# Experts of a mixture taken in an order computed on chip: large and small in turn

**Profile.** The page is one execution under the profiler, slowest core; times in us unless marked ns, Lnnn a source line. Parts: engine busy times, 40 slices in busy tenths (PEclk is TensorE's granted clock), DMA queues, the critical chain, the costliest instruction groups (busy, mean ns, idle before and its releaser), DMA issues.

```text
span 2264.4 us, 26410 instructions
## 1 busy us (share of the span) xinstructions
PE 1973.0 (87%) x10467; PEld 1295.5 (57%) x10468; DVE 809.3 (36%) x1220; ACT 622.9 (28%) x970; POOL 17.8 (1%) x24
## 2 busy tenths in 40 slices
PE   5999999988999999699997877778777776999796
PEld 3757678876777778676797222222222223665585
DVE  2157643443222233556655000000000002654685
ACT  3225332323222123434343100000000002553573
POOL 0000000000000000000000000000000000000000
PEclk7999999998999999899997999999999998999898
DMA  7740003323455442230062899999999998776593
GB/s 293 269 163 20 1 1 112 111 76 112 149 186 186 149 149 86 77 102 11 20 200 80 332 405 409 405 409 405 410 405 410 405 410 302 259 246 212 210 374 131
DMA packets 177938, 492.05 MB, mean 217 GB/s; under 512 B 8706, under 2 KB 70568, under 8 KB 171688
## 3 DMA queue, kind: packets, MB, share of 16 engines
q1 hardware_dynamic: 175792, 488.14, 57.8%
q10 hardware_dynamic: 2040, 2.41, 0.3%
HBM read 489.48 MB, written 1.05 MB: 217 GB/s over the span
## 4 chain that ended last, share of the span: by engine, by line
PE 67%; DMA 25%; DVE 4%; ACT 2%; issue 2%; SPq 0%; DVEq 0%; ACTq 0%
DMA ring<-in_moe_w 23%; PE ps L963 7%; PE ps L874 5%; PE ps L982 5%; PE ps L1012 4%; PE ps L850 4%; PE ps L853 4%; PE ps L854 4%; PE ps L762 3%; PE ps L801 2%; PE ps L802 2%; PE ps L800 2%; PE ps L741 2%; PE ps L750 2%; PE ps L648 2%
## 5 line engine op out<-in xcount | busy, mean ns | idle before, releaser
L982 PE MATMUL ps<-ring,R_mem 128*64 128x512 f32 (+3 forms) x2048 | 355.3, 505 | 85.3 <-DMA ring<-in_moe_w 82.2
L982 PEld LDWEIGHTS ps<-ring,R_mem 128*64 128x64 f32 (+1 forms) x2048 | 111.2, 131 | 313.8 <-DMA ring<-in_moe_w 171.0
L1812 DVE TENSOR_TENSOR e_parts<-ring,e_parts 128x2048 fp32r<-128x2048 f32 x84 | 192.0, 2291 | 91.2 <-ACT e_parts L1341 90.9
L1023 PE MATMUL ps<-ring 128*64 128x512 f32 (+1 forms) x896 | 178.1, 551 | 45.6 <-DMA ring<-in_moe_w 40.3
L1830 DVE TENSOR_TENSOR R_mem<-R_mem,ps 128x512 f32<-128x512 f32 (+2 forms) x28 | 16.4, 587 | 536.1 <-PE ps L982 536.1
L1341 ACT ACTIVATE e_parts<-ring 128x2048 fp32r<-128x2048 f32 x84 | 160.5, 1915 | 139.0 <-PE ps L982 59.1
L963 PE MATMUL ps<-e_parts,he_parts 128*128 128x512 f32 x672 | 168.3, 406 | 22.3 <-DVE e_parts L1812 22.3
L963 PEld LDWEIGHTS ps<-e_parts,he_parts 128*128 128x128 f32 x672 | 127.4, 193 | 58.4 <-DVE e_parts L1812 24.8
L850 PE MATMUL ps<-hT_hi,ffw_hi 128*128 128x512 f32 x352 | 140.7, 400 | 9.3 <-DMA ring<-in_dense_w 5.7
L1023 PEld LDWEIGHTS ps<-ring 128*64 128x64 f32 (+1 forms) x896 | 47.5, 129 | 168.8 <-issue 88.3
L853 PE MATMUL ps<-hT_lo,ffw_hi 128*128 128x512 f32 x352 | 139.6, 396 | 0.0
(11 more groups left out here) (269 smaller groups left out, 3110.5 us busy)
## 6 DMA issues: line engine op xcount, KB each, us to landing
ring<-in_moe_w SPq DMA_DIRECT2D x336, 1024.0 KB, 13.2
ring<-in_w_ada SPq DMA_DIRECT2D x48, 1024.0 KB, 7.1
ring<-in_dense_w SPq DMA_DIRECT2D x33, 1024.0 KB, 10.1
ring<-in_w_in SPq DMA_DIRECT2D x22, 1024.0 KB, 7.8
ring<-in_w_out SPq DMA_DIRECT2D x8, 1024.0 KB, 6.6
ring<-in_w_o_mla SPq DMA_DIRECT2D x8, 512.0 KB, 3.6
ring<-in_w_o_gqa SPq DMA_DIRECT2D x8, 512.0 KB, 4.6
ring<-in_w_in SPq DMA_DIRECT2D x4, 768.0 KB, 7.8
```

Source lines behind the costliest of these rows:

```text
L982: mm = pe.matmul(ps[v.width * c:v.width * c + v.width, v.up_t[m] + half, at:at + wide], hTe[:, k, v.at:v.at + v.width], w[:, kk * cols + c ...
L1023: mm = pe.matmul(ps[v.width * cc:v.width * cc + v.width, v.y_t_bank, 0:n], gT_t(i)[:, v.width * c:v.width * c + v.width], w[:, at + cc * n ...
L1812: dve.tensor_tensor(e_parts[:, j % 3, 1, :], ring[x_slot(j)][:, 0:2048], e_parts[:, j % 3, 0, :], ALU.subtract).then_inc(sem("x_lo"), 1)
```

**Starting point.**

| | us |
|---|---|
| median of 3 runs | 2262.09 (2261.99 to 2264.83) |
| the profiled execution's own time | 2266.16 |
| its span in the profile | 2264.4 |
| first matmul of expert 0 | at 1249.64 |
| PE busy in the span | 1973.0 (87%) |
| granted PE clock, mean | 0.961 of full |
| `in_moe_w` loads | 336 of 1 MB, median 13.2 from issue to landing |

**Computes.**

```python
def moe_swiglu(h, router, w1, w3, w2):
    logits = (h @ router).astype(jnp.float32)
    top_val, top_idx = lax.top_k(logits, TOP_K)              # TOP_K = 2, N_EXPERTS = 8
    top_w = jax.nn.softmax(top_val, axis=-1)
    combine = jnp.sum(jax.nn.one_hot(top_idx, N_EXPERTS, dtype=jnp.float32) * top_w[..., None],
                      axis=-2).astype(h.dtype)
    y = jnp.zeros_like(h)
    for e in range(N_EXPERTS):
        y = y + combine[..., e:e + 1] * swiglu(h, w1[e], w3[e], w2[e])
    return y
```

**Patch.** After the routing, VectorE ranks experts 1 to 7 by token count (ties to the lower index) and writes an int32 row `order`: the largest, the smallest, the second largest, the second smallest and so on. Expert 0 stays first. Each engine's loop now counts turns and reads `order[turn]` from SBUF into a register, which picks the token count and body, the weights to load, the gathered tokens and the combine weights. Semaphore counts go by the turn. SyncE issues expert 0's 42 loads and waits for `order` before the others.

```diff
@@ experts(eng, name, body)
-                e = nc.snap(at, min_val=0, max_val=NE - 1)
+                turn = nc.snap(at, min_val=0, max_val=NE - 1)
+                e = eng.value_load(order[0:1, bass.ds(turn, 1)], min_val=0, max_val=NE - 1)
                 count = eng.value_load(cnt[0:1, bass.ds(e, 1)], min_val=0, max_val=LAT)
...
-                    body(e, Tiling(*tiling))
+                    body(turn, e, Tiling(*tiling))
+                    eng.wait_ge(sem("order_ready"), 1)
@@ sync
-            with sp.Fori(0, NE) as e:
-                for j, (s, m, q) in enumerate(XSLABS):
...
+            for j in range(NX):
+                expert_slab(0, 0, j)
+            sp.wait_ge(sem("order_ready"), 1)
+            with sp.Fori(1, NE) as turn:
+                e = sp.value_load(order[0:1, bass.ds(turn, 1)], min_val=0, max_val=NE - 1)
+                for j in range(NX):
+                    expert_slab(turn, e, j)
@@ gpsimd
+            pool.wait_ge(sem("order_ready"), 1)
+            with pool.Fori(1, NE) as turn:
+                e = pool.value_load(order[0:1, bass.ds(turn, 1)], min_val=0, max_val=NE - 1)
                 at = pool.value_load(first[0:1, bass.ds(e, 1)], min_val=0, max_val=2 * LAT)
-                pool.wait_ge(slab_used, e * NX + (n_slabs - NX + XLAST[LAST_S, "w3"] + 1))
+                pool.wait_ge(slab_used, turn * NX + (n_slabs - NX + XLAST[LAST_S, "w3"] + 1))
                 pool.tensor_copy(hTe[:, :, :], hAll[:, :, bass.ds(at, LAT)]).then_inc(sem("hTe_ready"), 1)
@@ vector, expert
-                        ins = dve.tensor_scalar(C_oh(n)[:, t, :], slots, pos_g[:, at // G, t, bass.ds(e, 1)],
-                                                wgt[:, t, bass.ds(e, 1)], ALU.is_equal, ALU.mult)
+                        ins = dve.tensor_scalar(C_oh(n)[:, t, :], slots, pos_g[:, at // G, t, bass.ds(which, 1)],
+                                                wgt[:, t, bass.ds(which, 1)], ALU.is_equal, ALU.mult)
@@ vector, before its expert loop
+            then(dve.tensor_tensor(a3, other, own, ALU.is_gt))
+            then(dve.tensor_tensor(b3, other, own, ALU.is_equal))
+            then(dve.tensor_tensor(b3, b3, lower[:, others, others], ALU.mult))
+            then(dve.tensor_tensor(a3, a3, b3, ALU.add))
+            then(dve.tensor_reduce(turn_a, a3, AX.X, ALU.add))
+            dve.tensor_scalar(turn_b, turn_a, -2.0, float(2 * n), ALU.mult, ALU.add)
+            then(dve.tensor_scalar(cmp_b[:, 0, 32:32 + n], turn_a, 2.0, 1.0, ALU.mult, ALU.add))
+            then(dve.tensor_tensor(turn_a, cmp_b[:, 0, 32:32 + n], turn_b, ALU.min))
...
+            then(dve.tensor_reduce(turn_b, a3, AX.X, ALU.add))
+            dve.tensor_copy(order[:, others], turn_b).then_inc(sem("order_ready"), 1)
+            dve.wait_ge(sem("order_ready"), 1)
             dve.wait_ge(sem("hAll_a"), KD // 2)
             experts(dve, "dve", expert)
```

More of the change, by code:

```diff
@@ L341, in build @@
         cntf = sb("cntf", [P, NE])
+        order = sb("order", [P, NE], I32)
         offf = sb("offf", [P, NE])
@@ L482, in _, with expert_slab @@
             w2 = a["moe_w2"][0].rearrange("e (f p) n -> p (e f) n", p=P)
-            with sp.Fori(0, NE) as e:
-                for j, (s, m, q) in enumerate(XSLABS):
[L485 to L492, removed]
+            def expert_slab(turn, e, j):
+                s, m, q = XSLABS[j]
+                sp.wait_ge(slab_used, turn * NX + (n_slabs + j - RING + 1))
+                if m == "w2":
+                    src = w2[:, bass.ds(e * FET + (XS_AT[s] // P + 2 * q), 2), :]
+                else:
+                    nk = 2048 // XS[s]
+                    src = (w1 if m == "w1" else w3)[:, bass.ds(e * KD + nk * q, nk), XS_AT[s]:XS_AT[s] + XS[s]]
+                dst = ring[x_slot(j)][:, 0:2048].rearrange("p (k n) -> p k n", k=src.shape[1])
+                sp.dma_start(dst, src).then_inc(loaded[x_slot(j)], 16)
+            for j in range(NX):
[5 more added lines that the diff above has]
+                    expert_slab(turn, e, j)
             for t in range(2):
@@ L530, in _ @@
             pool.wait_ge(sem("first_ready"), 1)
-            with pool.Fori(1, NE) as e:
+            pool.wait_ge(sem("order_ready"), 1)
+            with pool.Fori(1, NE) as turn:
+                e = pool.value_load(order[0:1, bass.ds(turn, 1)], min_val=0, max_val=NE - 1)
                 at = pool.value_load(first[0:1, bass.ds(e, 1)], min_val=0, max_val=2 * LAT)
-                pool.wait_ge(slab_used, e * NX + (n_slabs - NX + XLAST[LAST_S, "w3"] + 1))
+                pool.wait_ge(slab_used, turn * NX + (n_slabs - NX + XLAST[LAST_S, "w3"] + 1))
                 pool.tensor_copy(hTe[:, :, :], hAll[:, :, bass.ds(at, LAT)]).then_inc(sem("hTe_ready"), 1)
@@ L915, in _, with expert @@
             pe.wait_ge(sem("hAll_v"), KD // 2)
-            def expert(e, v):
+            def expert(e, which, v):
                 used = pe.snap(e * NX)
@@ L1757, in _ @@
             dve.tensor_copy(cntf[:, :], ps[:, 3, 2 * NE:3 * NE])
+            dve.tensor_copy(order[:, 0:1], iota[:, 0:1])
             then(dve.tensor_copy(pos[:, :, :], ps[:, 3, 0:2 * NE].rearrange("p (t e) -> p t e", t=2)))
@@ L1881, in _ @@
             then(dve.tensor_tensor(wgt[:, :, 0:NE], ex[:, :, :], bc(dinv[:, :].unsqueeze(2), [P, 2, NE]), ALU.mult))
+            others = slice(1, NE)
+            n = NE - 1
+            a3 = cmp_a[:, 0, 0:n * n].rearrange("p (e j) -> p e j", e=n)
+            b3 = cmp_a[:, 1, 0:n * n].rearrange("p (e j) -> p e j", e=n)
+            turn_a, turn_b = cmp_b[:, 0, 0:n], cmp_b[:, 1, 0:n]
+            other = bc(cntf[:, others].unsqueeze(1), [P, n, n])
+            own = bc(cntf[:, others].unsqueeze(2), [P, n, n])
+            then(dve.tensor_tensor(a3, other, own, ALU.is_gt))
[6 more added lines that the diff above has]
+            then(dve.tensor_tensor(turn_a, cmp_b[:, 0, 32:32 + n], turn_b, ALU.min))
+            then(dve.tensor_tensor(a3, bc(turn_a.unsqueeze(1), [P, n, n]), bc(iota[:, others].unsqueeze(2), [P, n, n]),
+                                   ALU.is_equal))
+            then(dve.tensor_tensor(a3, a3, bc(iota[:, others].unsqueeze(1), [P, n, n]), ALU.mult))
+            then(dve.tensor_reduce(turn_b, a3, AX.X, ALU.add))
+            dve.tensor_copy(order[:, others], turn_b).then_inc(sem("order_ready"), 1)
+            dve.wait_ge(sem("order_ready"), 1)
             dve.wait_ge(sem("hAll_a"), KD // 2)
```

**Effect.** About level: a run takes 0.35% less time than it did.

| | before | changed |
|---|---|---|
| median, us | 2262.2 (2261.68 to 2264.83, 6 runs) | 2254.83 (2251.8 to 2257.03, 6 runs) |
| ratio, 95% interval | | 0.9965 (0.9952 to 0.9978) |
| span in the profile | 2264.4 | 2255.3 |
| granted PE clock | 0.961 | 0.964 |

The change is faster by 0.35%, about 7.4 us, where 26 us were forecast. The order on chip is 0, 6 (133 tokens), 3 (45), 7 (72), and then the four other small experts, those of up to 64 tokens; the counts follow from the reference's routing. In what follows the steady cycle is that of a small expert behind a small one.

What follows compares the result with a forecast made beforehand. Loads at 407 GB/s bound the small experts, PE and what feeds it experts 6 and 7. Two savings of 13.5 us give 27, less 1 given back, so 2236 us, range 2229 to 2249.

Steps and rivals of the forecast that it cites:

- the forecast mechanism: A small expert after each large one finds six slabs loaded and saves 13.5 us; two of these give 27 us.
- a term that the forecast put at nothing: Expert 7, now after a small one, refills the ring while its first operands are split and costs about the same.
- the worth of a full ring: At each small expert behind a large one: up to 15.5 us of loaded slabs, less about 2, so 13.5 us.
- the loads to start again: At a small expert behind a large one, restarting the loads was charged about 2 us against the 15.5 us.
- the 27: Total saving in us claimed for the two small experts that follow a large one, 13.5 us each.
- Expert 7 costs about the same: Expert 7, now after a small one, refills the ring while its first operands are split, so no change was counted.
- third saving: After the last large expert, 12.7 us of matmuls use slabs already there; counted as the second saving, nothing extra.
- The reading and use of the order: Reading an order entry costs each queue perhaps 1 us per expert, hidden where five loads are in flight; 1 us given back.
- The way to the slow side: Every expert pays 3.06 us again before its first matmuls, on the load queue too: 21 us, 2283 us; slower 0.03.
- The 185.4 us between two gathers: Expert 6's time, read from gathers at 1883.02 and 2068.40, against 108.1 us for a small expert.
- the stretch from 1350 to 1870 us: Read as six experts of at most 64 tokens one after another, bound by loads at 407 GB/s, PE busy 408.67 of 520 us.

**Why the prediction was wrong: a full ring is also a stopped queue.**

**What was right.** Small experts (up to 64 tokens) are bound by the loads (407 GB/s, a wait for nearly every slab), large ones by PE and what feeds it, and the ring of six slabs stands full behind a large one. The order on chip came out as read, and a small expert behind a large one does find six slabs loaded: PE waits for no load until its eleventh. The direction was right, the size was not: 2254.83 us against 2236 forecast and a range of 2229 to 2249; 7.4 us saved against 26. Even the direction rests on the forecast mechanism only in part: it brought 2.0 us, and a term that the forecast put at nothing brought as much or more, which is luck.

**The step that failed is the worth of a full ring.** The sum took six slabs of 2.58 us, less 2 us for the loads to start again, 13.5 us for each small expert behind a large one. Measured from the end of one expert's scatter to the end of the next, such an expert takes 103.8 us behind the largest and 110.4 us behind the second largest, against 108.1 us in the steady cycle, behind another small one: 4.3 us saved and 2.3 us lost, together 2.0 us of the 27. This is the main cause of the small outcome. Two sizes in the term were wrong.

- The bank is smaller. In the steady cycle one slab has landed as the expert begins and the second lands 1 us later (the fourth, the first that PE waits for, lands 6.1 us after the scatter, and they come every 2.57 us), so the sixth is there 11.3 us after the scatter. A ring that is full at the scatter is 11.3 us ahead, not 15.5.
- The restart is dearer. A full ring stops the queue, and nothing frees a slab while the large expert ends, scatters and the next one uses its first. The trace of the changed kernel shows 8 us at 3 to 4 GB/s at both places, and 4 us more at about 240 GB/s. Loads in flight would have covered the same work of PE. The sum charged 2 us for this, a figure for which no row stood. Behind the largest expert it took 5.8: the eleventh slab is there 18.6 us after the scatter against 24.0 in the cycle, 5.5 us earlier and not 11.3, nor the 13.5 of the sum; 1.2 of the 5.5 are lost again at a later load. The Trainium skill, "DMA: Bandwidth & Descriptors", section "Anatomy of one DMA — SWDGE (gpsimd) path", gives a fixed cost of about 2 us per transfer and a rate of 436 GB/s; an estimate by it for a slab is 2.0 + 2.4 = 4.4 us. It is told of another issuing path; behind the largest expert the quickest landing took 5.3 us from issue. Either is only the last part of the stop.

That a full ring in front of a small expert is no gain by itself was shown with the old order: when PE was made to wait for the sixth slab of each small expert, every start was on a full ring, the small expert took 115.0 to 116.1 us instead of 108.1, and the kernel 2298.11 us (ratio 1.0169). The traffic fell to 11 GB/s for 6 us behind the wait, not under it. A loss of about a third of that came also with a wait for the fourth slab (2273.18 us, ratio 1.0055), where PE began at half its clock as well (granted 0.50, 1.2 GHz), after 6 us without work, and the loads stopped for some 2 us; so the two runs show the direction and not the exact price of the stop.

**Behind the second largest expert even the rest is lost.** The two small experts reach their eleventh slab 18.6 and 24.9 us after the scatter. Of the 6.3 us between them, 4.43 are idle time of PE ahead of its first matmul that the profile puts to issue, and 1.6 are a slower first group (10.46 against 8.84 us): behind the idle time the granted clock was 0.50 and 0.66 in the first two stretches of 2 us, and behind the largest expert, where PE did not pause, 1.00. There the scatter itself takes 8.8 us, against 3.67, and may cover an equal delay; no run shows that. The idle time came again, 4.54 us, when the order was by falling size and a small expert followed the second largest. The Trainium skill, "Runtime: NRT & Kernel Launch", section "Instruction fetch mechanics", says that a taken branch out of the two pages held breaks the sequential fetch and stalls. The idle time could be that, but with the small experts split over two neighbouring copies of their body, PE showed no idle time at any change of copy. What makes it is open.

**"Expert 7 costs about the same" missed too, in the other direction.** Behind a small expert the second largest, expert 7, takes 140.1 us; behind the largest 142.5 in the kernel before and 144.9 with the changed kernel's code in the old order. That is 2.4 to 4.8 us, as much as a full ring gives. DVE, which splits its operands, is the later one behind a large expert: PE waits for it ahead of the first matmul, 10.90 us with the old order written out and 8.07 in the changed kernel, 2.8 of the 4.8 us.

```profile
2111.00 19.09 PE L977 MATMUL ps<-e_parts,he_parts 128*128 128x512 f32 x72 [10.90 <-DVE e_parts L1827]
```

```profile
1670.59 18.12 PE L977 MATMUL ps<-e_parts,he_parts 128*128 128x512 f32 x72 [8.07 <-DVE e_parts L1827]
```

The kernel that only put one small expert between the two large ones, and kept a large one last, took 2253.45 us (ratio 0.9959, 0.9945 to 0.9973), as fast as the whole change. The second small expert behind a large one brings nothing, and neither does ending on a small expert.

**The end was no third saving, as said.** From the last scatter to the end the changed kernel takes 18.0 us, and 17.7 with its code in the old order.

**The reading and use of the order is nearly free, as said.** With the order 1 to 7 written out, everything else as changed, the kernel took 2263.77 us, ratio 1.0010 (1.0001 to 1.0019). The way to the slow side that the prediction named, 3 us per expert and 21 in all, did not come.

**Two readings were off without weight in the sum.** The 185.4 us between two gathers was taken for expert 6's time; from scatter to scatter it takes 210.6, as the gather comes four slabs and a scatter ahead of the expert's end. And the stretch from 1350 to 1870 us holds experts 1 to 5, five and not six: expert 0 scatters until 1355.26.

**A row that would have told it.** Expert 0 starts on a full ring in the kernel before: its first matmul is at 1249.64, PE waits for no load until the eleventh slab, and its scatter ends at 1355.26 (timeline of PE).

```profile
1270.71 1.94 PE L982 MATMUL ps<-ring,R_mem 128*64 128x512 f32 x8 [0.32 <-DMA ring<-in_moe_w]
...
1353.27 1.99 PE L1075 MATMUL ps<-R_mem 64*128 64x512 f32 x8 [0.78 <-ACT R_mem L1412]
```

That is 105.6 us; the next one takes 108.2 from its first matmul, and 13.5 less would be 94.7. The first group of matmuls ran slower at expert 0 (11.65 us, where the changed kernel has 8.84 behind the largest expert), which accounts for 2.8 at most. These rows of the trace before would have shown that the term is far too large.

**What to carry to other kernels.**

A full ring is worth the loads that it is ahead of the stream when the next stage begins, less the time for which it stops them from there on, until they run at full rate again. Before pricing a new order by it, look for a place in the trace where the same stage already starts on a full ring, and read the traffic column around it: in a stage bound by loads, time without traffic is a loss. And check each neighbour pair of an order on its own: here, of three pairs, the small expert behind the largest saved 4.3 us, the second largest behind a small one 2.4 to 4.8, and the small one behind the second largest cost 2.3.

**What the runs showed of the hardware.**

- Pauses of PE of 6 and 11 us were followed by a granted clock of 0.50 to 0.68, and the first matmuls of the next expert took 10.3 to 11.8 us instead of 8.84. So even a wait of 6 us under which the loads ran on at 400 GB/s wasn't free: 2 to 3 us per expert, with a stop of the loads of some 2 us behind it.
- The stretch from the last scatter to the end took 15.4 us in the kernel before and in the two kernels with an added wait, and 17.5 to 18.0 us in the others, the one with two copies of the small body among them, whatever the order. These 2 us lie in code that no experiment touched. PE's wait for DVE ahead of expert 6 moved likewise with the rest of the program, from 12.6 us in the first three kernels to 8.6 in the one with two copies of the small body and 9.1 in the one with the old order written out. Why is open.
